# Moving four gate projections from the softmax stage into the retention loop of a streaming encoder layer

## The diff under test

Gates 0 to 3 are issued in the first four steps of the retention loop, each behind the decayed product of that step, and ScalarE copies them out there. The softmax stage issues the other eight: the gate between transposition rounds (0, 1) and (2, 3) of heads 1 to 3 is gone, and so is the last one, behind the last scores. Since bank 7 now holds gates in the loop, the sums of squares use two halves of bank 2 instead of banks 7 and 2, and each sum waits for the root of the one before it, not of the one before that. The arithmetic is unchanged.

```diff
+EARLY_GATES = 4
@@ TensorE
+            def gate(i):
+
+                if i:
+                    pe.wait_ge(S["gate_ev"], i)
+                pair(f"gate{i}", 7, ho_own).then_inc(S["unit_done"], 1)
+
             pe.wait_ge(S["fm_ev"], len(GROUPS) + 2)
             for s in range(HEADS + 2):
                 h = s
@@
                     mm(ps[:, 5 + h % 2, 256:256 + P], rk_t[:, h, E:QW], rq_t[:, h, E:QW], True, True).then_inc(S["pt_done"], 1)
+                if s < EARLY_GATES:
+                    gate(s)
                 h = s - 1
@@
                 h = s - 2
                 if 0 <= h < HEADS:
                     pe.wait_ge(S["o_sq_done"], h + 1)
-                    if h >= 2:
-                        pe.wait_ge(S["o_rt"], h - 1)
+                    if h:
+                        pe.wait_ge(S["o_rt"], h)
                     for b in range(2):
-                        last = mm(ps[:, SUM_BANKS[h % 2], 0:Q], ones[:, :], o_sq[:, h % 2, b, :], b == 0, b == 1)
+                        last = mm(pair_bank(2)[:, h % 2, :], ones[:, :], o_sq[:, h % 2, b, :], b == 0, b == 1)
                     last.then_inc(S["o_ssq"], 1)
@@
-            filled = iter(range(12))
+            filled = iter(range(EARLY_GATES, 12))
             for h in range(HEADS):
                 scores(2 * h)
                 gate(next(filled))
                 if h:
-                    turn_weights(h - 1, (0, 1))
-                    gate(next(filled))
-                    turn_weights(h - 1, (2, 3))
+                    turn_weights(h - 1, (0, 1, 2, 3))
                 scores(2 * h + 1)
                 gate(next(filled))
-            gate(next(filled))
@@ ScalarE
-                act.activation(inv_b[:, h % 2, 0:Q], ps[:, SUM_BANKS[h % 2], 0:Q], ACT.Sqrt, bias=eps[:, :],
+                act.activation(inv_b[:, h % 2, 0:Q], pair_bank(2)[:, h % 2, :], ACT.Sqrt, bias=eps[:, :],
                                scale=1.0 / DV).then_inc(S["o_rt"], 1)
 
+            def gate_out(i):
+                unit_wait(act, f"gate{i}")
+                act.activation(gates[:, i // 4, 2 * (i % 4):2 * (i % 4) + 2, :], pair_bank(7), ACT.Copy).then_inc(S["gate_ev"], 1)
+
+            gate_out(0)
+
             for h in range(HEADS + 1):
+                if h + 1 < EARLY_GATES:
+                    gate_out(h + 1)
                 if h < HEADS:
                     act.wait_ge(S["o_cp"], h + 1)
@@
-            filled = iter(range(12))
+            filled = iter(range(EARLY_GATES, 12))
             for h in range(HEADS):
                 gate_out(next(filled))
                 if h:
-                    weights_out(h - 1, (0, 1))
-                    gate_out(next(filled))
-                    weights_out(h - 1, (2, 3))
+                    weights_out(h - 1, (0, 1, 2, 3))
                 softmax(2 * h)
                 gate_out(next(filled))
                 if h == HEADS - 1:
                     x_high(0)
                 softmax(2 * h + 1)
             x_high(1)
-            gate_out(next(filled))
             ax_out(0)
```

More of the change, by code:

```diff
@@ L1041, in x_high @@
                 act.activation(x_hi[f % 2][:, :, :], x_rows[:, 0:KT, f * P:(f + 1) * P], ACT.Copy).then_inc(S["xh_done"], 1)
-            def gate_out(i):
-                unit_wait(act, f"gate{i}")
-                act.activation(gates[:, i // 4, 2 * (i % 4):2 * (i % 4) + 2, :], pair_bank(7), ACT.Copy).then_inc(S["gate_ev"], 1)
             def softmax(n):
```

## The program it belongs to

```python
def layer(x, ple, pos, past, lp, layer_idx):
    h = rms_norm(x, lp['g_mix'])
    z = h @ lp['w_in']
    rq, rk, rv, rg, dq, dk, dv, ga, gb = jnp.split(z, SPLIT_IDX, axis=-1)
    ...
    # retention, per head: intra = (q k^T * decay) v ; inter = (q S) * q_decay ; S_new = decayed S + k^T v
    o_r, S_new = retention_prompt(rq, rk, rv, log_g)
    o_r = rms_norm(o_r).reshape(B, T, RET_V) * jax.nn.silu(rg)
    branch_a = o_r @ lp['w_ret_br']
    ...
    # differential attention, per head: softmax of two maps, a = p[0] - lam * p[1]
    o_d = diff_attn_prompt(dq, dk, dv, lam)
    branch_b = o_d @ lp['w_da_br']
    m = jax.nn.sigmoid(ga) * branch_a + jax.nn.sigmoid(gb) * branch_b
    x = x + m @ lp['w_out']
    ...
```

## Where the time went without the edit

| | us |
|---|---|
| median of 3 runs | 728.96 |
| lowest, highest | 725.69, 823.69 |
| span of the profiled execution (slowest core) | 718.9 |
| spans of the eight cores | 707.4 to 718.9 |
| PE busy | 679.8 (95%) |
| DVE busy | 356.5 (50%) |
| ACT busy | 240.4 (33%) |

### Profiler output for the unedited kernel

The page is one execution under the profiler, slowest core; times in us unless marked ns, Lnnn a source line. Parts: engine busy times, 40 slices in busy tenths (PEclk is TensorE's granted clock), DMA queues, the critical chain, the costliest instruction groups (busy, mean ns, idle before and its releaser), DMA issues.

```text
span 718.9 us, 10950 instructions; the slowest of 8 cores (707.4 to 718.9 us)
## 1 busy us (share of the span) xinstructions
PE 679.8 (95%) x4430; PEld 599.3 (83%) x4430; DVE 356.5 (50%) x715; ACT 240.4 (33%) x607; POOL 111.7 (16%) x152
## 2 busy tenths in 40 slices
PE   4959999899988899999999999999999999999997
PEld 4947788779766788877576678999999999999997
DVE  3396755987889521022678664220231255564103
ACT  2513444665665542110233343440100033332011
POOL 0443436344422000020000000000000100000100
PEclk7988999999999999985799999999999999999999
DMA  8730033002300911730333442001368888887893
GB/s 255 266 117 30 2 118 117 16 23 101 117 20 1 308 70 25 269 117 1 117 124 140 147 143 93 1 1 40 130 217 280 285 291 284 280 291 217 282 306 137
DMA packets 16242, 103.81 MB, mean 144 GB/s; under 512 B 1730, under 2 KB 3298, under 8 KB 7616
## 3 DMA queue, kind: packets, MB, share of 16 engines
q1 hardware_dynamic: 14512, 95.60, 38.9%
q0 software_dynamic: 1680, 7.52, 3.2%
HBM read 100.19 MB, written 2.92 MB: 143 GB/s over the span
## 4 chain that ended last, share of the span: by engine, by line
PE 84%; DVE 9%; DMA 3%; ACT 2%; issue 2%; SPq 0%; DVEq 0%
PE ps L469 81%; DMA wbuf<-in_w 3%; DVE sq_t L1172 2%; DVE zn L1199 1%; DVE turned L1228 1%; DVE xg L1171 1%; PE ps L690 1%; PE ps L564 1%; ACT sq_z L885 1%; DVE turned L1220 1%; PE ps L689 1%; DVE rot L1218 1%; DVE rot L1219 0%; ACT z L879 0%; PE ps L528 0%
## 5 line engine op out<-in xcount | busy, mean ns | idle before, releaser
L469 PE MATMUL ps<-ho,wbuf 128*128 128x136 f32 (+1 forms) x1024 | 133.4, 289 | 8.5 <-DMA wbuf<-in_w 6.4
L469 PEld LDWEIGHTS ps<-ho,wbuf 128*128 128x128 f32 x1024 | 129.4, 191 | 10.1 <-DMA wbuf<-in_w 6.8
L469 PE MATMUL ps<-xn,wbuf 128*128 128x136 f32 x832 | 97.0, 279 | 0.0
L469 PEld LDWEIGHTS ps<-xn,wbuf 128*128 128x128 f32 x832 | 96.7, 190 | 0.0
L469 PE MATMUL ps<-w_hi,xs_hi 128*128 128x512 f32 x168 | 70.8, 422 | 6.6 <-POOL xs_lo L385 6.6
L469 PE MATMUL ps<-w_lo,xs_hi 128*128 128x512 f32 x168 | 68.7, 409 | 0.0
L469 PE MATMUL ps<-w_hi,xs_lo 128*128 128x512 f32 x168 | 68.4, 407 | 0.0
L385 POOL TENSOR_TENSOR xs_lo<-xg,xs_hi 128x512 fp32r<-128x512 f32 x42 | 53.1, 1274 | 85.2 <-ACT xs_hi L940 85.2
L469 PEld LDWEIGHTS ps<-w_hi,xs_hi 128*128 128x128 f32 x168 | 33.2, 197 | 14.7 <-POOL xs_lo L385 7.4
L469 PE MATMUL ps<-hid,wbuf 128*128 128x136 f32 x352 | 40.9, 279 | 0.0
L469 PEld LDWEIGHTS ps<-hid,wbuf 128*128 128x128 f32 x352 | 40.8, 190 | 0.0
(11 more groups left out here) (234 smaller groups left out, 1097.9 us busy)
## 6 DMA issues: line engine op xcount, KB each, us to landing
wbuf<-in_w SPq DMA_DIRECT2D x55, 1024.0 KB, 5.6
wbuf<-in_w SPq DMA_DIRECT2D x8, 2048.0 KB, 8.1
wbuf<-in_w SPq DMA_DIRECT2D x16, 704.0 KB, 5.5
xg<-in_x_t SPq DMA_DIRECT2D x4, 896.0 KB, 27.5
x_rows<-in_x_rows SPq DMA_DIRECT2D x1, 2048.0 KB, 7.7
cst<-in_cst POOLq DMA_DIRECT2D x1, 2023.5 KB, 10.1
x_rows<-in_x_rows SPq DMA_DIRECT2D x1, 1536.0 KB, 12.8
x_rows<-in_x_rows SPq DMA_DIRECT2D x1, 1024.0 KB, 15.2
```

Source lines behind the costliest of these rows:

```text
L469: return pe.matmul(out, lhs, rhs, start=start, stop=stop)
```

## Forecast, written ahead of the run

PE's queue was taken to bound both stages. Loop +5.3, first scores -2.3 and softmax stage -4.5 sum to -1.5 us if the clock holds; starting from 727.3, the forecast was 726.0 us, range 719.0 to 732.0.

## On the chip

New time over old: 1.0267, so slower.

The changed kernel takes 1.0267 times the kernel before, 95% interval 1.0182 to 1.0352: about 19 us slower. Its five runs lie between 742.99 and 752.11 us (median 749.07), those of before beside them at 725.69, 726.05 and 728.96 us, with two more at 737.31 and 823.69. In some runs cores of one die get a lower clock, and every ratio here compares the other runs alone: two of five for the changed kernel (742.99 and 749.07 us), for the short fill and for the cut gates, three of four for the full fill. The forecast was 726.0 us, 719.0 to 732.0.

A forecast was written before the change was run, and what follows sets the result against it.

The forecast's parts named there:

- The loop's price: Retention loop: four gates of 3.98 us added, clock kept up by them, so the loop ends 5.3 us later.
- The loop's length with the gates: Retention loop: from 310.49 us, ending near 349.4 us if the gates keep the clock up.
- the 2.3 us expected back from the first scores: First scores after the loop: 3.9 instead of 6.2 us if the gates keep the clock up.
- the softmax stage, first scores included: First scores and softmax stage: 2.3 us and 4.5 us back.
- The softmax stage at full clock: Softmax stage: 1.3 us a head back, 3.8 for three, plus about 0.7 for the last gate, together 4.5 us.
- the last gate had covered the split of x: End of softmax stage: last gate covered ScalarE's and VectorE's first split of x; removal gives about 0.7 us.
- The clock in the softmax stage: Softmax stage: no clock fall named; the clock was asked about only for the loop.

The follow-up runs named there:

- short fill: Changed kernel plus unread matmuls in TensorE's waits: 7 between transposition rounds of heads 1 to 3, 10 before the first product with x; 1.0099 times the kernel before.
- full fill: Changed kernel plus 16 unread matmuls in each of the four places the moved gates left; 1.0174 times the kernel before.

## Review

### Why the prediction was wrong

**The main cause.** Moving the four gates cost 15.6 us in the retention loop (22.15 to 37.78 us, median of the cores), and the softmax stage gave none of it back (86.51 to 87.80 us) although 16 us of matmuls had left it. There the gates had been filling waits of TensorE for VectorE's low parts. Without them TensorE idled 10.1 us (three waits of 2.1, one of 2.8, one of 1.1 us) and, worse, its granted clock fell toward the lower of its two levels (1.2 instead of 2.4 GHz) around the waits that stand between or before transposes, the three of 2.1 us and the one of 1.1 us. With useless matmuls put into the four places of the gates alone, 1.8 us in each of three and 2.5 us in the last, the clock no longer fell anywhere in the stage behind the first scores. The stage then took 80.93 us at a clock of 1.00 on four cores (median of the eight 81.65 us), and the kernel 1.0099 instead of 1.0267 times the kernel before.

**The loop's price: wrong on seven cores of eight.** The prediction set the loop at +5.3 us. It took its base from the one core that the page profiles, whose loop was mostly at a clock of 0.50 and took 33.61 us, and expected the gates to repair that clock. The other seven cores had it at full clock, in 22.15 us; there was nothing to repair, and a full queue took the gates at nearly their whole price: 15.6 us, 0.8 of it from the shared bank (22.94 us with that change alone). The loop's length with the gates, 38.9 us by the forecast, was right (37.78). For the same reason the 2.3 us expected back from the first scores did not exist: on the other cores these took 3.9 us before, too. These two terms, -2.3 and +5.3 against 0 and +15.6, make 12.6 us of the miss by the medians.

The time goes by the slowest core, however, and there the loop's term was near: on the slowest core of each profile the loop went from 33.61 to 40.98 us, +7.4. The low clock was not gone from the changed kernel; it lay at the loop's end on one core and cost 3.2 us, where it had cost 11.5. Whether the gates made it shorter or chance did is not shown: with the gates cut to two matmuls each it cost 3.2 us as well, again on one core. On this pair of cores the miss lies in the softmax stage, first scores included (forecast -6.8, measured +2.9 us), in the products with x (0, measured +4.1) and in a later start of the loop (0, measured +7.8), which is one difference between two runs.

**The softmax stage at full clock: nearly right.** The forecast was that the rounds of transposes would wait for VectorE's low parts, that the last gate had covered the split of x, and that only 4.5 us would come back. With the clock held by fills it was 5.6 us (86.51 to 80.93). The wait in each head came out at 2.08 us.

**The clock in the softmax stage: missed altogether.** This is the step that fails by either count. The prediction asked what the clock would do in the loop and never asked it of the stage that lost its dense matmuls. The falls cost 87.80 - 80.93 = 6.9 us there. The products with x, which the prediction left unchanged, took 69.97 us instead of 66.60 behind the new wait for e_e, 3.4 us more. Before they had taken 64.3 to 67.4 us by core, in the changed kernel 69.9 to 70.0 on every core; with the places filled with whole gates the median was 65.04. The sum by stages is 15.6 + 1.3 + 3.4 = 20.3 us, against 19.6 from the medians of the cores' totals.

The Trainium skill, "TensorE: Matmul & The Clock Gate", section "What's actually happening", says that the slow clock is the array's default and that activity releases it. The trace agrees: the scores behind each of the waits of 2.08 us run slow and the clock is at 1.00 in the dense gate that follows. The section "A second HAM failure mode: psum-queue depth-cycling" says of another kernel that frequent short idles between groups of matmuls can make the clock swing between its levels. The trace agrees that short idles can do it: idles of 2.08 us between transposes were followed by scores of 5.58 and 6.08 us instead of 3.88.

**What stays open.** Whether a fall follows from the idle time alone or from the idle time together with the thin transposes around it was not taken apart; the fill changes both. The traces point to the transposes. Behind the wait of 2.8 us with a gate ahead and products behind the clock stayed at 1.00 for 5.5 us. And in the kernel before, core 0 has a low stretch in the products with x behind 2.4 us of transposes with no wait ahead of them:

```profile
432.00:435.60 3.60, 3.60 (x19) 3.60 (x18) 1.40 (x5) 0.90 (x3) 0.00 (x0) 0.53 0.00 0
```

The kernel with its early gates cut to two matmuls each measured 1.0019, where its stages, 7.1 us longer from loop to end, would make 1.010. In the runs compared, the median of its cores is longer than before: 720.1 and 720.6 us, against 712.9 to 717.2. Its slowest core, though, stood only 3.4 and 3.5 us above that median, against 6.4 to 9.3 us before. So the larger part of the gap is in how far the slowest core stands out; why it stood out less is not known.

### What to carry to other kernels

Before work is moved out of a stage to shorten it, ask what it covers there: four of the twelve gates stood where TensorE otherwise waits, 9 us in all. If the work must go, look at the granted clock of the stage that loses it, and put nothing or something cheap in the hole by measurement: with 1.8 us of useless matmuls in a wait of 2.1 us, the scores behind it took 3.88 instead of 5.58 or 6.08 us. And before taking a stage's base from the profiled core, compare the other cores at the same stage. Here one of eight had a clock of 0.50 in the loop: the other seven show what the work costs, but that core set the kernel's time, so both have to be forecast.

### What the hardware showed that I had not expected

- Adding matmuls shortened the kernel. Whole gate units of useless work, 16 us in all, took 6.3 us off the stretch from loop to end (415.7 to 409.4).
- The clock can fall around idles of only 2 us: with 2.08 us of wait between transposes, the windows behind showed 0.79, 0.62 and 0.66.
- The retention loop, 22 us of small matmuls, kept a clock of 1.00 on seven cores and fell to 0.50 after 8 us on one (33.61 against 22.15 us), with the same instructions; the kernel that changed the bank alone showed the same on one core (34.45 against 22.94 us).
